# Z-gate weights of a hybrid decoder layer: column tiles in place of whole row-block loads

## The diff under test

There are three edits. In the gated stage the load of Wvg moves from ahead of the barrier to behind it, and the memsets come first. In the z stage the weights come as 12 column tiles of 128 columns (1024 rows, one load of 512 KB and one VectorE cast each, three bf16 buffers, four staging buffers), each fetched while the tile before it is multiplied; the loop now goes over column tiles outside and token groups inside. The first weight tile of the projection stage is fetched during the last z tile, ahead of the barrier, and not behind it. `pf.pump(n)` issues the casts of loads in flight and then n new loads; `pf.flush()` pumps until nothing is left.

```diff
--- before.py
+++ after.py
@@ -658,12 +658,12 @@
     ring3 = Ring("pb", [banks[i] for i in range(6)])
     oring3 = Ring("ob", [banks[6], banks[7]])
 
-    load_w(Wvg, KV, w_in[:, C_VG:C_VG + 1024], 1024, 8, scale=ngT)
     S.op("dve", [], ["Sfinit"], lambda: nc.vector.memset(Sf, 0.0))
     S.op("dve", [], ["Sbinit"], lambda: nc.vector.memset(Sb_, 0.0))
     for a in glr_r.aps:
         S.op("dve", [], ["glrinit"], lambda: nc.vector.memset(a, 1.0))
     S.barrier()
+    load_w(Wvg, KV, w_in[:, C_VG:C_VG + 1024], 1024, 8, scale=ngT)
 
     pre3 = {}
 
@@ -843,45 +843,28 @@
 
     if stop_after <= 3:
         return nc, S
-    A3b = Arena(XBASE)
-    load_w = make_loader(A3b)
-    Wzg = A3b.alloc([128, 8, 1024], BF16)
-    Wza = A3b.alloc([128, 8, 512], BF16)
-    sz_r = Ring("sz", [A3b.alloc([128, 512], F32) for _ in range(2)])
-    ring3b = Ring("pb", [banks[i] for i in range(8)])
-    load_w(Wzg, "Wzg", w_in[:, C_ZG:C_ZG + 1024], 1024, 8, scale=ngT)
-    load_w(Wza, "Wza", w_in[:, C_ZA:C_ZA + 512], 512, 8, scale=ngT)
-    for tg in range(4):
-        tok = slice(tg * 512, (tg + 1) * 512)
-        for (Wz, wk, dstT, nfc) in ((Wzg, "Wzg", ubT, 8), (Wza, "Wza", uaT, 4)):
-            for fc in range(nfc):
-                zb, zbank = ring3b.next()
-                for c in range(8):
-                    S.op("pe", [wk], [zb], lambda: nc.tensor.matmul(
-                        zbank, lhsT=Wz[:, c, fc * 128:(fc + 1) * 128], rhs=hTo[:, c, tok], start=(c == 0), stop=(c == 7)))
-                szk, sz = sz_r.next()
-                S.op("act", [zb], [szk], lambda: nc.scalar.activation(out=sz, in_=zbank, func=AF.Silu))
-                S.op("dve", [szk], ["uT"], lambda: nc.vector.tensor_tensor(
-                    out=dstT[:, fc, tok], in0=dstT[:, fc, tok], in1=sz, op=ALU.mult))
-    S.barrier()
-
-    if debug:
-        S.dma("sp", "dbg1", [], ["dbg"], dbg["ua"], uaT)
-        S.dma("sp", "dbg2", [], ["dbg"], dbg["ub"], ubT)
-        S.barrier()
-
-    yT = hTh
     A4 = Arena(XBASE)
     stg4 = Ring("stg4_", [A4.alloc([128, 8, 128], F32) for _ in range(4)])
     wfc_r = Ring("wfc", [A4.alloc([128, 28, 128], BF16) for _ in range(3)])
     sg_r = Ring("sg", [A4.alloc([128, 512], F32) for _ in range(2)])
     y1_r = Ring("y1", [A4.alloc([128, 512], F32) for _ in range(2)])
     assert A4.top <= XW
-    A4h = Arena(X3)
-    Wo = A4h.alloc([128, 8, 1024], BF16)
-    Wpg = A4h.alloc([128, 8, 1024], BF16)
-    Wpl = A4h.alloc([128, 2, 1024], BF16)
-    ring4 = Ring("pb", [banks[i] for i in range(8)])
+    A3b = Arena(X3)
+    zt_r = Ring("zt", [A3b.alloc([128, 8, 128], BF16) for _ in range(3)])
+    sz_r = Ring("sz", [A3b.alloc([128, 512], F32) for _ in range(2)])
+    ring3b = Ring("pb", [banks[i] for i in range(8)])
+
+    def z_steps(c0, zkey, zt):
+        def dma():
+            sk, st = stg4.next()
+            S.dma("sp", sk, [], [sk], st, w_in[:, c0:c0 + 128].rearrange("(c p) n -> p c n", p=128))
+            return sk, st
+
+        def cast(h):
+            sk, st = h
+            S.op("dve", [sk, "const"], [zkey], lambda: nc.vector.tensor_tensor(
+                out=zt, in0=st, in1=ngT[:, 0:8].to_broadcast([128, 8, 128]), op=ALU.mult))
+        return [(dma, cast)]
 
     def fc_steps(fc, wkey, wt):
         cols = slice(fc * 128, (fc + 1) * 128)
@@ -904,6 +887,43 @@
             steps.append((dma, cast))
         return steps
 
+    wtiles = [wfc_r.next() for _ in range(8)]
+    zjobs = [(C_ZG + fc * 128, ubT, fc) for fc in range(8)] + [(C_ZA + fc * 128, uaT, fc) for fc in range(4)]
+    ztiles = [zt_r.next() for _ in zjobs]
+    pf.add(z_steps(zjobs[0][0], *ztiles[0]))
+    pf.flush()
+    for n, (c0, dstT, fc) in enumerate(zjobs):
+        if n + 1 < len(zjobs):
+            pf.add(z_steps(zjobs[n + 1][0], *ztiles[n + 1]))
+        elif True:
+            pf.add(fc_steps(0, *wtiles[0]))
+        zk, zt = ztiles[n]
+        for tg in range(4):
+            tok = slice(tg * 512, (tg + 1) * 512)
+            zb, zbank = ring3b.next()
+            for c in range(8):
+                S.op("pe", [zk], [zb], lambda: nc.tensor.matmul(
+                    zbank, lhsT=zt[:, c, :], rhs=hTo[:, c, tok], start=(c == 0), stop=(c == 7)))
+            szk, sz = sz_r.next()
+            S.op("act", [zb], [szk], lambda: nc.scalar.activation(out=sz, in_=zbank, func=AF.Silu))
+            S.op("dve", [szk], ["uT"], lambda: nc.vector.tensor_tensor(
+                out=dstT[:, fc, tok], in0=dstT[:, fc, tok], in1=sz, op=ALU.mult))
+            pf.pump(1)
+    pf.flush()
+    S.barrier()
+
+    if debug:
+        S.dma("sp", "dbg1", [], ["dbg"], dbg["ua"], uaT)
+        S.dma("sp", "dbg2", [], ["dbg"], dbg["ub"], ubT)
+        S.barrier()
+
+    yT = hTh
+    A4h = Arena(X3)
+    Wo = A4h.alloc([128, 8, 1024], BF16)
+    Wpg = A4h.alloc([128, 8, 1024], BF16)
+    Wpl = A4h.alloc([128, 2, 1024], BF16)
+    ring4 = Ring("pb", [banks[i] for i in range(8)])
+
     def big_steps(dst, key, src, nchunk, scale=None):
         steps = []
         for c in range(nchunk):
@@ -923,9 +943,6 @@
             steps.append((dma, cast))
         return steps
 
-    wtiles = [wfc_r.next() for _ in range(8)]
-    pf.add(fc_steps(0, *wtiles[0]))
-    pf.flush()
     later = big_steps(Wo, "Wo", w_out, 8) + big_steps(Wpg, "Wpg", w_pg, 8, scale=pngT) + big_steps(Wpl, "Wpl", w_ple, 2)
     for fc in range(1, 8):
         pf.add(fc_steps(fc, *wtiles[fc]))
```

## What the kernel has to compute

```python
h = RMSNorm(x) * g
[qA,kA,vA,zA, qB,kB,vB,aB,zB, gA,gB] = h @ W_in      # W_in: 1024 x 10256, f32
yA = (dilated_attention(qA,kA,vA) * silu(zA)) @ W_projA       # zA: 512 columns
yB = (gated_linear_attention(qB,kB,vB,aB) * silu(zB)) @ W_projB   # zB: 1024 columns
y  = sigmoid(gA) * yA + sigmoid(gB) * yB
x  = x + y @ W_out
x  = x + (p @ W_ple) * sigmoid(RMSNorm(x) * g_ple @ W_ple_gate)
```

## Where the time went without the edit

| | us |
|---|---|
| median of three runs | 1757.12 (1715.44 to 1791.3) |
| the profiled execution's own time | 1709.44 |
| its span, slowest core (fastest core) | 1707.9 (1695.0) |
| TensorE matmul busy in the span | 1322.5 (77%) |
| VectorE / ScalarE busy | 956.4 (56%) / 861.9 (50%) |
| the 384 z matmuls (line 860) busy | 85.7, after 22.3 idle |
| the mean granted TensorE clock of that core | 0.929 of full |

### Profiler output for the unedited kernel

One profiled execution on the slowest core, in us unless ns is written; L12 is line 12 of the kernel. 1 busy time (PEld: TensorE's weight loads), 2 busy tenths in 40 slices (PEclk: granted clock), 3 DMA queues, 4 the chain that ended last, 5 costly groups with the idle time before them and its releaser, 6 DMA issues.

```text
span 1707.9 us, 29445 instructions; the slowest of 8 cores (1695.0 to 1707.9 us)
## 1 busy us (share of the span) xinstructions
PE 1322.5 (77%) x9184; PEld 723.2 (42%) x9184; DVE 956.4 (56%) x2177; ACT 861.9 (50%) x1796; POOL 141.1 (8%) x144
## 2 busy tenths in 40 slices
PE   0338889988887777774499988888398899988886
PEld 0224555544444333332355566555143444433332
DVE  3455778867776666664355565555343344434454
ACT  3565766657765554442255656666233344315664
POOL 0002222222212111110000000000000000000000
PEclk9999999989998888885699999999699999998998
DMA  4862110011200310000200000000501555223221
GB/s 111 241 209 78 62 33 11 11 47 60 68 22 14 97 56 21 20 14 25 74 1 2 2 2 2 2 2 2 148 1 34 145 161 161 68 71 114 100 99 62
DMA packets 69561, 104.60 MB, mean 61 GB/s; under 512 B 6784, under 2 KB 43904, under 8 KB 69408
## 3 DMA queue, kind: packets, MB, share of 16 engines
q1 hardware_dynamic: 67104, 94.34, 18.5%
q0 software_dynamic: 2304, 8.39, 1.4%
HBM read 90.06 MB, written 12.65 MB: 60 GB/s over the span
## 4 chain that ended last, share of the span: by engine, by line
PE 66%; ACT 10%; issue 8%; DVE 8%; DMA 7%; SPq 0%; DVEq 0%; ACTq 0%; POOL 0%; POOLq 0%
PE bank L452 8%; PE bank L457 7%; PE bank L947 6%; PE bank L860 5%; PE bank L943 5%; PE bank L466 5%; PE bank L708 4%; PE bank L734 3%; PE bank L1037 3%; ACT sb L548 3%; DMA sb<-xs 3%; PE bank L991 3%; DMA sb<-w_in 3%; PE bank L685 2%; PE bank L539 2%
## 5 line engine op out<-in xcount | busy, mean ns | idle before, releaser
L434 POOL TENSOR_TENSOR sb<-sb,sb 128x384 bf16<-128x384 f32 x117 | 131.2, 1137 | 517.7 <-PE bank L457 241.9
L452 PE MATMUL bank<-sb,sb 128*128 128x512 bf16 x552 | 160.7, 443 | 11.1 <-ACT sb L411 5.0
L548 ACT ACTIVATE sb<-bank 128x512 bf16<-128x512 f32 x192 | 104.5, 600 | 66.1 <-PE bank L558 40.2
L457 PE MATMUL bank<-sb,sb 128*128 128x512 bf16 x552 | 137.7, 394 | 0.1
L734 PE MATMUL bank<-sb,sb 128*128 128x512 bf16 x512 | 117.8, 379 | 20.6 <-ACT sb L679 20.6
L947 PE MATMUL bank<-sb,sb 128*128 128x512 bf16 x512 | 121.5, 380 | 0.0
L556 PE MATMUL bank<-sb,sb 128*128 128x65 bf16 x384 | 51.3, 200 | 75.6 <-ACT sb L548 71.3
L410 ACT ACTIVATE sb<-bank 128x512 f32<-128x512 f32 x117 | 69.3, 592 | 77.3 <-PE bank L452 24.6
L432 DVE TENSOR_TENSOR sb<-sb,sb 128x128 f32<-128x128 f32 x117 | 106.9, 945 | 2.2
L354 PE MATMUL bank<-sb,sb 128*128 128x128 bf16 x256 | 32.4, 306 | 94.9 <-DVE sb L346 93.9
L799 ACT ACTIVATE sb<-sb,sb 128x256 bf16<-128x256 f32 x124 | 63.1, 509 | 82.3 <-DVE sb L797 42.3
(11 more groups left out here) (141 smaller groups left out, 2575.7 us busy)
## 6 DMA issues: line engine op xcount, KB each, us to landing
sb<-xs SPq DMA_DIRECT2D x48, 512.0 KB, 6.0
sb<-w_in SPq DMA_DIRECT2D x96, 256.0 KB, 3.7
sb<-w_in SPq DMA_DIRECT2D x32, 512.0 KB, 4.9
out<-sb POOLq DMA_DIRECT2D x16, 512.0 KB, 3.2
scr<-sb SPq DMA_DIRECT2D x32, 130.0 KB, 1.8
sb<-scr SPq DMA_DIRECT2D x32, 130.0 KB, 2.5
sb<-w_pb SPq DMA_DIRECT2D x8, 512.0 KB, 4.8
sb<-w_out SPq DMA_DIRECT2D x8, 512.0 KB, 3.7
```

The lines of the kernel that those rows point to most:

```text
L434: lambda: S.op("pool", [tk], [ok], lambda: nc.gpsimd.tensor_tensor(out=on[:, :, 16:64], in0=raw[:, :, 16:64], in1=gb[:, 16:64].unsqueeze(1 ...
L452: S.op("pe", [Wsel["key"]], [kb], lambda: nc.tensor.matmul(kbank, lhsT=hsrc(L0, 128, d, c), rhs=Wsel["k"][:, c, :], start=(c == 0), stop=( ...
L457: S.op("pe", [Wsel["key"]], [vb], lambda: nc.tensor.matmul(vbank, lhsT=hsrc(L0, 128, d, c), rhs=Wsel["v"][:, c, :], start=(c == 0), stop=( ...
L548: S.op("act", [bk_], [Pk], lambda: nc.scalar.activation(out=PT, in_=bank_, func=AF.Exp, scale=0.125))
```

## Measured

The edit saved 1.6% of the run time.

The new kernel takes 1684.76 us (median, 1681.25 to 1687.7); the kernel before, with seven more executions added to its first three, 1712.42 us (median of ten). The ratio is 0.984, with a 95% interval of 0.9828 to 0.9852: 27.7 us faster, 1.6%, which is within 2%. The 1757.12 us that stood at the start was the median of those three, two of which lay some 45 us and more above the rest, and the ratios here leave such disturbed executions out.

The account below looks back on a forecast made before the run. TensorE was taken to bound the stages around the change, apart from waits for weights. Gains of 12.7, 9.3, perhaps 1 and 5 us sum to 28 us off 1709; allowing for scattered measured times, it said 1700 us, range 1668 to 1745.

Parts of the forecast that it names:

- The first z matmul needs one tile and starts 12.7 us earlier: Start of z stage: after one landing (6.51 us) and one cast (1.24 us), first matmul near 1217, 12.7 us earlier.
- A rival reading: Z-stage wait, eight-buffer test: three staging buffers were the limit; eight give 12 us of wait, 8 less; no chance given.
- The tiles after it come in time, 7.1 us each: Z stage: each next tile has 7.1 us, longer than a 6.51 us landing, so matmuls should stay dense.
- The way to a slower kernel: Z stage: tiles landing at 12.5 us each make it 150 us, the whole about 1738; chance of slower 0.03.
- The first tile of the projection stage loads under the last z tile, 9.3 us, and perhaps 1 us of slow clock: End of z stage: next matmul starts near 1318.6, saving 9.3 us, perhaps 1 us of the slow first group.
- The value weights of the gated stage load while the gate and key projections run: 5 us of 7.5: Gated stage: memsets precede the load, projections run under it; 5 us of 7.5 counted as saved.
- The first step: Gated stage: gate sums start near 832 instead of 839.50, the 7.5 us before any slow start.
- the slow start behind them: Gated stage: TensorE, having idled, starts its value matmuls slowly, leaving 5 us of the 7.5.
- The last step: Whole kernel: from 28 us saved on the profile's 1709 to 1700 us, as measured times reached from 1715 to 1791.
- The sum of the four gains: Whole kernel: gains at the z, projection and gated stages total 28 us, 1.6% of the profile's 1709.
- The chances: Whole kernel: 0.29 faster by over 2%, 0.68 within 2%, 0.03 slower.

## Review

### Why the prediction was right in its sum and wrong in its time

The cause of the 27.7 us (1712.42 to 1684.76, ratio 0.984) is idle time of TensorE taken away in three places, above all ahead of the z matmuls. There 4.19 MB of weights had to land first and now 0.5 MB have to; the wait fell from 20.55 to 6.85 us, half of the whole gain. With the column tiles alone the kernel was 12.0 us faster than before; with the column tiles kept and the first matmul made to wait for eight of them, 14 us of the gain were lost.

1. *The first z matmul needs one tile and starts 12.7 us earlier.* Right: 13.7 us. A rival reading, that three staging buffers with a cast between their loads had set the old wait, fell: with eight buffers for the row blocks the wait went only from 20.55 to 17.75 us and the time by 0.12%, within the noise, the DMA engines of one core being busy for 88.6% of the time before and 100% then. With these full engines its loads averaged 274 to 390 GB/s, by core. The Trainium skill (HBM Reference, section "Specifications (TRN2)") says that a core gets about 358 GB/s while both cores of a domain stream; seven of the eight cores lay below that and one above, and whether its neighbour was loading at the same moment no run here shows.

2. *The tiles after it come in time, 7.1 us each.* Right: the z stage took 85.7 us before and 85.9 after. The way to a slower kernel, tiles cut from 512-byte pieces that land much later than row blocks, had some truth in it (229 to 277 GB/s by core, against 274 to 390 for row blocks, with the DMA engines busy for 94% and more in both), but a tile needs far less than that rate: 0.5 MB in 7.1 us is 74 GB/s.

3. *The first tile of the projection stage loads under the last z tile, 9.3 us, and perhaps 1 us of slow clock.* Right, a little high: 8.5 and 0.7 us. With this tile alone loaded late again the kernel lost 9.5 us by its stretches. The prediction left one cast behind the last product, and the matmul 1.5 us after it; it came 2.6 us after (1301.96 to 1304.52). Two things make up the difference. All four casts of the tile write it under one name, so each waits for the one before it, on whichever engine. In the new kernel's timeline (start us, us, engine, line; in brackets idle time and its releaser), around the last product (line 909), VectorE sits idle for a cast of ScalarE, which in turn had waited for VectorE:

```profile
1300.15 1.22 DVE L883 TENSOR_TENSOR sb<-sb,sb 128x1024 bf16<-128x1024 f32 x1
...
1301.28 0.68 DVE L909 TENSOR_TENSOR sb<-sb,sb 128x512 bf16<-128x512 bf16 x1
1301.46 1.06 ACT L886 ACTIVATE sb<-sb 128x1024 bf16<-128x1024 f32 x1 [0.36 <-DVE sb L883]
1302.62 1.23 DVE L883 TENSOR_TENSOR sb<-sb,sb 128x1024 bf16<-128x1024 f32 x1 [0.65 <-ACT sb L886]
```

The wait for ScalarE cost 0.65 us. The other part is the barrier, which now comes behind the last cast: from the end of that cast to the first matmul 0.67 us passed (1303.85 to 1304.52), where it was 0.14 before. Whether casts under names of their own would win back the 0.65 us was not tried.

4. *The value weights of the gated stage load while the gate and key projections run: 5 us of 7.5.* Too high: 3.5 us by the stretches (403.6 to 400.1), 4.05 between the kernel with the column tiles alone (404.0) and the one that adds only this move (399.95). The mechanism was as forecast: TensorE does the projections early, then idles (17.4 us on core 3), and the gate sums wait for VectorE, which stands in its queue behind eight casts. The first step was right too: the gate sums began 27.5 us after the last copy of attention (median of the cores), where it had been 35.2, so 7.7 us earlier. The term that was mis-sized is the slow start behind them: 4.2 us of these went back, not 2.5. In the 10 us from the first gate sum the granted clock averaged 0.70 to 0.82 by core, where it had been 0.97 to 1.00. On core 3 the first 16 value matmuls took 5.61 us at 0.62, against 3.45 us at 1.00 before on core 7, which is 2.2 us; on the same cores 1.05 us more passed between the first gate sum and the first of them (1.50 against 0.45). The rest is not shown.

5. *The last step: from a sum of 28 us to 1700.* This is what failed. The sum of the four gains met the measured 27.7 almost exactly, in part by luck: one term was 1.0 us too low, the others together 2.8 too high, and the 1.5 us outside the stretches nearly made up for the 1.8 that this leaves. But the prediction did not subtract it from the 1709.4 us that the profiled execution took, which gives 1681, some 4 us below the 1684.76 that came. It added 19 us and said 1700, because the three times of the kernel before reached from 1715 to 1791 and the new median might share that spread. That spread did not come. Over ten executions the median of the kernel before stood at 1712.42, close to the profiled one, and those of the new kernel lay between 1681 and 1688. Against 1712.42 a forecast of 1700 says 12 us, where 27.7 came. The range, 1668 to 1745, was wide for the same reason. The chances, 0.68 for within 2%, rested on the sum and were sound.

### What to carry to other kernels

When a stage opens with a load behind a barrier, count the bytes that the first matmul's wait covers, and not the loads or buffers. If the matmuls on one tile take longer than the next tile takes to land, cut the weight so that the first wait covers one tile: that took 13.7 us here, while more buffers for the same bytes took 2.8. When a sum of waits is clear, subtract it from the profiled execution's own time, and do not let a few scattered times move the result.

### What the runs showed of the hardware

The granted clock of TensorE can fall after its matmuls have begun again. In the new kernel the wait ahead of the projection stage is only 4.2 us. Through it the clock stayed at 1.00, and the first matmul behind it started at 1304.52. The windows (stretch, length, busy us and instructions of PE, PEld, DVE, ACT and POOL, granted clock, DMA share, GB/s) show what followed:

```profile
1304.00:1304.50 0.50, 0.00 (x0) 0.01 (x1) 0.00 (x0) 0.00 (x0) 0.00 (x0) 1.00 0.00 0
1304.50:1305.00 0.50, 0.48 (x2) 0.21 (x3) 0.00 (x0) 0.00 (x0) 0.00 (x0) 0.78 0.00 0
1305.00:1305.50 0.50, 0.50 (x2) 0.15 (x1) 0.00 (x0) 0.00 (x0) 0.00 (x0) 0.50 0.28 78
...
1306.00:1308.00 2.00, 2.00 (x6) 0.69 (x5) 0.00 (x0) 0.00 (x0) 0.00 (x0) 0.50 0.92 200
1308.00:1310.00 2.00, 2.00 (x10) 0.93 (x9) 0.00 (x0) 0.96 (x1) 0.00 (x0) 0.95 0.92 242
```

The clock fell from 1.00 (2.4 GHz) to 0.50 (1.2 GHz) about 0.3 us after the matmuls had begun, and rose again past 1308. On the eight cores the fall came between 0.5 us ahead of the first matmul and 0.6 us behind it. In the kernel before, with 12.5 us of waiting, it came within the wait (core 7; on every core the clock stood at 0.50 ahead of the first matmul):

```profile
1319.40:1320.40 1.00, 0.00 (x0) 0.00 (x0) 0.00 (x0) 0.04 (x1) 0.00 (x0) 1.00 1.03 263
1320.40:1321.40 1.00, 0.00 (x0) 0.00 (x0) 0.00 (x0) 0.59 (x1) 0.00 (x0) 0.50 1.05 304
```

So shortening this wait from 12.5 to 4.2 us did not remove the slow start. In the first 10 us behind it the clock averaged 0.73 to 0.86 over the eight cores before, and 0.83 to 0.85 after; the projection stage became 0.7 us shorter.

The Trainium skill (TensorE: Matmul & The Clock Gate, section "Loop structure matters more than you think") says that a long wait for DMA ahead of the matmuls lets the clock drop and that they then run cold. The kernel before agrees: the clock fell in the 12.5 us wait, and the first matmuls behind it ran at 0.50. No shorter wait than 4.2 us was looked at here.

The z matmuls behind the 8.6 us wait of the new kernel began at 0.50 as well, but that wait did not cause it: on that core the clock had fallen between 1198 and 1200, among the last, interrupted matmuls of the gated stage (0.74 on average there, and 0.50 from 1200 on).

Column tiles also cost transfer rate: 247 against 299 GB/s on the same core, and 229 to 277 against 274 to 390 over all eight, with the DMA engines busy for 94% of the time and more in both. The two kernels differ in the number of transfers in flight too (four and eight), so the part of the 512-byte pieces alone was not isolated.
